# The first blocks behind three layer norms multiply tokens not yet normed

## The edit

The first four blocks of fox and of MLA and the first three of S5 multiply the raw tokens times the norm's weight, split into high and low as each raw tile appears under the output blocks of the mixer before. The weight and the bias are two more columns of the operand (258 instead of 256), so that a block yields the product with the weighted tokens, with the weight and with the bias. On the way out VectorE computes (mean * weight column - product) * root, and ScalarE takes it with scale -1 and the bias column as its bias. The last step of the mean is issued after six tiles of the first raw block. The later blocks use the normed tokens as before. In MLA the four gate blocks z come first, ahead of the latents. In fox these four blocks no longer use the wide form.

```diff
@@ -46,6 +46,7 @@
 
 QUARTERED = 4
 LEAD = dict(gate_in1=2, fox_in=3, mla_in=3, s5_in=2, s5_glu=4)
+OPEN = dict(fox_in=4, mla_in=4, s5_in=3)
 SSD_OUT_LEAD = 3
 EARLY_RING = 8
 LATE_RING = 4
...
 def mla_order():
 
-    out = [("lat", i) for i in range(8)] + [("k_pe", 0)] + [("z", h) for h in range(4)]
+    out = [("z", h) for h in range(4)] + [("lat", i) for i in range(8)] + [("k_pe", 0)]
     out += [("q_pe", i) for i in range(8)]
     for h in range(0, MLA_HEADS, 2):
         out += [("q", h), ("q", h + 1), ("k", h), ("k", h + 1), ("v", h), ("z", 4 + h // 2)]
...
-def by_halves(units, n):
-
-    return [pair[i] for i in range(2) for pair in units[:n]] + [u for pair in units[n:] for u in pair]
+def by_halves(units, n, whole=0):
+
+    rest = units[whole:]
+    return [u for pair in units[:whole] for u in pair] + [pair[i] for i in range(2) for pair in rest[:n]] \
+        + [u for pair in rest[n:] for u in pair]
 
 
 def sequence():
...
             units = [[first[name] + 2 * b, first[name] + 2 * b + 1] for b in BLOCK_ORDER[name]]
-            out += [("split", u) for u in by_halves(units, LEAD[name])]
+            out += [("split", u) for u in by_halves(units, LEAD[name], OPEN.get(name, 0))]
             continue
         if name == "ssd_out":
...
@@ -539,6 +544,10 @@
             unit_at[0] = tile // UNIT_TILES
             slots = len(blocks)
             opened = before.opened if before else 0
+            n_raw = before.n_raw if before else 0
+            if n_raw:
+                before.raw_blocks = blocks[:n_raw]
+                before.raw_ends = [n + 1 for n in ends[:n_raw]]
             if behind:
                 behind.attach(out_at, [b for b in blocks[out_at:] if b])
 
...
@@ -605,11 +614,13 @@
                 dve.reduce_sum(norm_root[:, :], block.both.rearrange("p v t -> p t v"), AX_X).then_inc(halves_added, 1)
 
             def taken_by(g, taker):
-                return isinstance(blocks[g], Block) and blocks[g].taker == taker
+                return g >= n_raw and isinstance(blocks[g], Block) and blocks[g].taker == taker
...
             def scalar(act):
                 if opened:
                     before.open_scalar(act, lambda n: split_hi(act, n0 + n))
+                elif n_raw:
+                    before.begin_scalar(act, lambda n: split_hi(act, n0 + n))
                 elif before:
                     before.begin_scalar(act, lambda i: split_hi(act, n0 + AHEAD + (i >= 3) + (i >= 5)))
                 for g in range(opened, slots):
...
@@ -976,17 +989,23 @@
 
 
 
-            def __init__(self, n, mean_bank, var_bank, out=True):
-
+            def __init__(self, n, mean_bank, var_bank, n_raw=0):
+
+                self.n, self.n_raw = n, n_raw
                 self.sums, self.var = [psum[mean_bank][:, i * T:i * T + T] for i in range(2)], psum[var_bank][:, 0:T]
                 self.d = at_work(f"ln_d{n}", [P, KT, T], 0)
-                self.half, self.mean, self.off = (at_work(f"ln_{name}{n}", [P, T], 48 + i)
+                self.half, self.mean, self.off = (at_work(f"ln_{name}{n}", [P, T], 49 + i)
                                                   for i, name in enumerate(("half", "mean", "off")))
-                self.acc = [at_work(f"ln_acc{n}_{i}", [P, T], 51 + i) for i in range(2)]
+                self.acc = [at_work(f"ln_acc{n}_{i}", [P, T], 52 + i) for i in range(2)]
+                self.shifts = at_work(f"ln_shifts{n}", [P, 8], 54)
+                if n_raw:
+                    self.raw = at_work(f"ln_raw{n}", [P, 2, KT, T + 2], 16, F32R)
+                    self.raw_high, self.raw_low = signal("tiles_whole", KT + 1), signal("tiles_whole_too", KT + 1)
                 self.added, self.squares_added = signal("ln_added", 13), signal("ln_squares_added", 3)
                 self.half_summed, self.half_ready = signal("ln_half_summed", 1), signal("ln_half_ready", 1)
                 self.centred, self.squared = signal("ln_centred", KT), signal("tiles_squared", KT)
                 self.means, self.vars, self.spread = signal("ln_means", 1), signal("tiles_summed", 1), signal("ln_spread", 1)
+                self.raw_scaled = signal("ln_spread", n_raw)
                 self.rooted = signal("tiles_rooted", 1)
                 self.shifted, self.scaled = signal("ln_shifted", KT // 2), signal("tiles_scaled", KT // 2)
 
@@ -994,7 +1013,72 @@
                 self.affine([(xT[:, k:k + 2, :], [(param("ln_g", n * KT + i, n * KT + i + 1),
                                                    param("ln_b", n * KT + i, n * KT + i + 1), "act") for i in (k, k + 1)],
                               pair_of(act_hi, 0, k), pair_of(act_lo, 0, k)) for k in range(0, KT, 2)])
-                self.out = out
+                self.out = n_raw > 0
+
+            def weight(self, k):
+                return param("ln_g", self.n * KT + k, self.n * KT + k + 1)
+
+            def raw_columns_high(self, act):
+                act.wait_ge(taken["dve"], self.counts[0])
+                for i, name in enumerate(("ln_g", "ln_b")):
+                    one = act.activation(self.raw[:, 0, :, T + i], param(name, self.n * KT, self.n * KT + KT), ACT.Copy)
+                one.then_inc(self.raw_high.sem, 1)
+
+            def raw_columns_low(self, dve):
+                dve.wait_ge(self.raw_high.sem, self.raw_high.at(1))
+                for i, name in enumerate(("ln_g", "ln_b")):
+                    one = dve.tensor_tensor(self.raw[:, 1, :, T + i], param(name, self.n * KT, self.n * KT + KT),
+                                            self.raw[:, 0, :, T + i].bitcast(F32), ALU.subtract)
+                one.then_inc(self.raw_low.sem, 1)
+
+            def raw_split_high(self, act, k):
+                act.wait_ge(taken["dve"], self.counts[k])
+                act.activation(self.raw[:, 0, k, 0:T], xT[:, k, :], ACT.Copy, scale=self.weight(k)) \
+                   .then_inc(self.raw_high.sem, 1)
+
+            def raw_split_low(self, dve, k):
...
+                dve.wait_ge(self.raw_high.sem, self.raw_high.at(k + 2))
+                dve.scalar_tensor_tensor(out=self.raw[:, 1, k, 0:T], in0=xT[:, k, :], scalar=self.weight(k),
+                                         in1=self.raw[:, 0, k, 0:T].bitcast(F32), op0=ALU.mult, op1=ALU.subtract) \
+                   .then_inc(self.raw_low.sem, 1)
+
+            def raw_rhs(self, kk, part, w):
+                return self.raw[:, part, kk, 0:w]
+
+            def raw_wait(self, pe, kk):
+
+                if kk == 0:
+                    pe.wait_ge(taken["dve"], self.counts[KT - 2])
+                if kk == 6:
+                    self.finish_sums(pe)
+                pe.wait_ge(self.raw_low.sem, self.raw_low.at(kk + 2))
+
+            def raw_block(self, take, place, bias=None):
+
+                return Block(KT, T + 2, self.raw_rhs, take, place=place, bias=bias)
+
+            def raw_scale(self, dve, j):
+
+                ordered = order["vector"]
+                block, rest = self.raw_blocks[j], (self.half, self.off)[j % 2][:, :]
+                dve.wait_ge(multiplied, self.raw_ends[j])
+                if j >= 2:
+                    dve.wait_ge(taken["act"], self.raw_blocks[j - 2].count)
+                shift = self.shifts[:, j:j + 1]
+                if block.bias is None:
+                    dve.tensor_copy(shift, block.bank[:, T + 1:T + 2])
+                else:
+                    dve.tensor_tensor(shift, block.bank[:, T + 1:T + 2], block.bias, ALU.add)
+                dve.scalar_tensor_tensor(out=rest, in0=self.mean[:, :], scalar=block.bank[:, T:T + 1],
+                                         in1=block.bank[:, 0:T], op0=ALU.mult, op1=ALU.subtract).then_inc(ordered.sem, 1)
+                dve.wait_ge(ordered.sem, ordered.step())
+                dve.tensor_tensor(rest, rest, norm_root[:, :], ALU.mult).then_inc(self.raw_scaled.sem, 1)
+
+            def raw_take(self, act, j):
+
+                act.wait_ge(self.raw_scaled.sem, self.raw_scaled.at(j + 1))
+                self.raw_blocks[j].take(act, (self.half, self.off)[j % 2][:, :], self.shifts[:, j:j + 1]) \
+                    .then_inc(taken["act"], 1)
 
             def sum(self, pe, half):
                 pe.wait_ge(self.added.sem, self.added.at((7, 13)[half]))
...
@@ -1049,6 +1133,10 @@
                     self.square(act, *self.at[r - 1])
                 if r == 15:
                     self.square(act, *self.at[15])
+                if r == 1 and self.n_raw:
+                    self.raw_columns_high(act)
+                if 1 <= r < KT and self.n_raw:
+                    self.raw_split_high(act, r - 1)
 
             def centre(self, dve, a, end):
                 dve.wait_ge(self.half_ready.sem, self.half_ready.at(1))
@@ -1060,8 +1148,16 @@
             def vector(self, dve, r):
                 if r in self.at:
                     self.centre(dve, *self.at[r])
+                if r == 1 and self.n_raw:
+                    self.raw_columns_low(dve)
+                if 1 <= r < KT and self.n_raw:
```

(133 more changed lines are left out.)

1 line of the change is left out of this document (added).

## What the kernel has to compute

```python
def layer_norm(x, g, b):
    xf = x.astype(jnp.float32)
    mu = jnp.mean(xf, -1, keepdims=True)
    var = jnp.mean(jnp.square(xf - mu), -1, keepdims=True)
    return ((xf - mu) * lax.rsqrt(var + LN_EPS) * g.astype(jnp.float32) + b.astype(jnp.float32)).astype(x.dtype)
...
def fox_mixer(h, w_in, f_bias, w_out):
    ...
    q, k, v, z, f = jnp.split(h @ w_in, [W, 2 * W, 3 * W, 4 * W], axis=-1)
    ...
def mla_mixer(h, positions, w_in, q_norm, kv_norm, w_q_up, w_kv_up, w_out):
    ...
    q_lat, kv_lat, k_pe, z = jnp.split(h @ w_in, [MLA_Q_RANK, MLA_Q_RANK + MLA_KV_RANK, MLA_Q_RANK + MLA_KV_RANK + MLA_ROPE], axis=-1)
    ...
def s5_mixer(h, w_in, lam_re, lam_im, log_step, b_re, b_im, c_re, c_im, d_skip, w_glu, b_glu, w_out):
    ...
    u, z = jnp.split(h @ w_in, 2, axis=-1)
    ...
def second_block(x, positions, ln_g, ln_b, ...):
    h = x
    for i in range(DEPTH_2):
        ...
        h = layer_norm(ALPHA * h + out.astype(h.dtype), ln_g[i], ln_b[i])
    return h
```

## The kernel as it stood

| what | value |
|---|---|
| time, median of 3 runs | 3478.27 us (3469.82 to 3486.32) |
| profiled execution, span | 3481.7 us |
| TensorE products, busy | 3318.7 us, 95% |
| VectorE busy | 2240.0 us, 64% |
| ScalarE busy | 1839.3 us, 53% |
| last statistics of the norms ahead of fox and S5 begin (L1066) | 2086.56 and 3008.48 us |
| one centring operation of VectorE, 128x256 (L1056) | 0.42 us |
| 2090 to 2112 us, behind the first norm: granted TensorE clock, share of full | 0.69 |
| 2160 to 2400 us: the same | 1.00 |

### Its profile

The page is one execution under the profiler, slowest core; times in us unless marked ns, Lnnn a source line. Parts: engine busy times, 40 slices in busy tenths (PEclk is TensorE's granted clock), DMA queues, the critical chain, the costliest instruction groups (busy, mean ns, idle before and its releaser), DMA issues.

```text
span 3481.7 us, 55238 instructions
## 1 busy us (share of the span) xinstructions
PE 3318.7 (95%) x22787; PEld 2952.9 (85%) x22787; DVE 2240.0 (64%) x3060; ACT 1839.3 (53%) x2892; POOL 475.0 (14%) x739
## 2 busy tenths in 40 slices
PE   7999999999899999999999998999998999899997
PEld 3588888888688999999999887888888998799996
DVE  3587777642545456676666667666666555799866
ACT  2344434232456745777676345555536564678644
POOL 0010011101000000000000012777220000222002
PEclk9999999999999999999999999999999999999999
DMA  9754456642233555555554554666554434455454
GB/s 359 250 182 163 171 194 216 230 139 97 76 126 133 169 178 194 181 181 176 187 181 154 174 182 167 208 206 202 180 181 141 140 130 161 156 170 168 159 180 148
DMA packets 174889, 608.45 MB, mean 175 GB/s; under 512 B 21840, under 2 KB 21872, under 8 KB 172848
## 3 DMA queue, kind: packets, MB, share of 16 engines
q1 hardware_dynamic: 145440, 495.54, 42.0%
q0 software_dynamic: 28624, 107.29, 9.0%
q10 hardware_dynamic: 576, 2.10, 0.2%
HBM read 596.27 MB, written 8.57 MB: 174 GB/s over the span
## 4 chain that ended last, share of the span: by engine, by line
PE 76%; DVE 8%; ACT 7%; DMA 6%; issue 3%; SPq 0%; ACTq 0%; DVEq 0%
PE psum_all L573 21%; PE psum_all L569 16%; PE psum_all L571 16%; PE psum_all L566 11%; DMA raw<-in_stream 5%; ACT w_hi L496 2%; DVE w_lo L503 2%; DMA mod_early<-in_stream 1%; PE psum_all L832 1%; PE psum_all L1480 1%; ACT ssd_seg L2208 1%; DVE xT L855 1%; PE psum_all L1450 1%; PE psum_all L731 1%; DVE ln_d L1056 1%
## 5 line engine op out<-in xcount | busy, mean ns | idle before, releaser
L573 PE MATMUL psum_all<-act_parts,w_lo 128*128 128x256 f32 (+1 forms) x6704 | 2014.1, 300 | 0.0
L503 DVE TENSOR_TENSOR w_lo<-raw,w_hi 128x1024 fp32r<-128x1024 f32 x866 | 1067.1, 1246 | 880.1 <-ACT w_hi L496 879.2
L569 PE MATMUL psum_all<-act_parts,w_hi 128*128 128x256 f32 (+1 forms) x4464 | 1413.0, 317 | 43.6 <-DVE act_parts L952 33.9
L571 PE MATMUL psum_all<-act_parts,w_hi 128*128 128x256 f32 (+1 forms) x4464 | 1383.4, 310 | 0.0
L496 ACT ACTIVATE w_hi<-raw 128x1024 fp32r<-128x1024 f32 x866 | 907.9, 1056 | 809.1 <-DMA raw<-in_stream 806.9
L573 PEld LDWEIGHTS psum_all<-act_parts,w_lo 128*128 128x128 f32 x6704 | 1287.4, 192 | 43.0
L569 PEld LDWEIGHTS psum_all<-act_parts,w_hi 128*128 128x128 f32 x4464 | 861.2, 193 | 115.4 <-issue 51.6
L571 PEld LDWEIGHTS psum_all<-act_parts,w_hi 128*128 128x128 f32 x4464 | 861.8, 193 | 43.9 <-issue 3.4
L566 PE MATMUL psum_all<-act_parts,w_hi 128*128 128x512 f32 x2240 | 803.3, 402 | 29.1 <-DVE w_lo L503 15.6
L566 PEld LDWEIGHTS psum_all<-act_parts,w_hi 128*128 128x128 f32 x2240 | 424.7, 190 | 137.5 <-issue 24.8
L855 DVE SCALAR_TENSOR_TENSOR xT<-mod_late,small,xT 128x1024 f32<-128x1024 f32 x210 | 256.5, 1279 | 2.9 <-DMA mod_late<-in_stream 0.6
(11 more groups left out here) (488 smaller groups left out, 3422.8 us busy)
## 6 DMA issues: line engine op xcount, KB each, us to landing
raw<-in_stream SPq DMA_DIRECT2D x858, 512.0 KB, 3.3
mod_late<-in_stream POOLq DMA_DIRECT2D x128, 512.0 KB, 4.4
mod_early<-in_stream SPq DMA_DIRECT2D x128, 256.0 KB, 6.5
ssd_seg<-acs_rows POOLq DMA_DIRECT2D x8, 1536.0 KB, 7.0
s_matrices<-s5p_made POOLq DMA_DIRECT2D x16, 384.0 KB, 3.9
raw<-in_stream SPq DMA_DIRECT2D x16, 256.0 KB, 4.7
s_made<-s_matrices POOLq DMA_DIRECT2D x16, 256.0 KB, 3.0
xT<-in_x SPq DMA_DIRECT2D x1, 2048.0 KB, 10.2
```

Of the source, the lines that this page charges most:

```text
L503: dve.tensor_tensor(w_lo[:, n % RING, :], raw[:, n % RING, :], w_hi[:, n % RING, :].bitcast(F32), ALU.subtract).then_inc(lo_ready, 1)
L569: pe.matmul(sums, w_hi[:, n % RING, cols], block.rhs(kk, HIGH, block.width), start=(kk == 0), stop=False)
L571: pe.matmul(sums, w_hi[:, n % RING, cols], block.rhs(kk, LOW, block.width), start=False, stop=False)
L573: last = pe.matmul(sums, w_lo[:, n % RING, cols], block.rhs(kk, HIGH, block.width), start=False, stop=(kk == block.kt - 1))
```

## Expected

It took TensorE's waits and low clock behind the three layer norms as the loss to remove: 3478 - 37 (waits and clock) + 9 (low weights running out) = 3450 us, range 3433 to 3467 with 8 chances in 10.

## On the chip

The edit cost 0.87% of the run time.

The changed kernel takes 3506.03 us (median of 4 runs, 3496.25 to 3511.19) against 3478.31 us before: ratio 1.0087, 95% interval 1.0064 to 1.011. It is slower, by about 30 us by the ratio (22 to 38), where 28 us less were forecast. The profiled spans are 3507.4 and 3481.7 us.

What follows compares the result with a forecast made beforehand.

Steps and rivals of the forecast that it cites:

- The wait and the low clock: Behind each norm TensorE waits, then runs at low clock: about 12.3 us each, three about 37 us, to be saved.
- I expect TensorE to run out of low weights once, near the tenth unit, for about 3 us a boundary: 9 us given back: Behind each norm, VectorE's weight splitting leaves TensorE short once, about 3 us; 9 us of the gain lost in all.
- taking out a raw block: On the way out of each raw block, VectorE does three added operations of about 0.42 us, 1.3 us a block.
- The strongest way to the other side: VectorE paces some 40 us behind each norm: no wait won, added work costs 20 us, 3498 us; slower had 0.08.

## Review

### Why the prediction was wrong

**Main cause.** The change made the kernel slower by about 30 us (ratio 1.0087) instead of 28 us faster. Nothing is won behind any norm, because the normed tokens come 17.8 us later (last low part 39.45 us after the last statistics begin, 21.65 us before): VectorE waits 8.3 us in the norm's loop, where it and ScalarE take turns, and has more weight splits and the raw blocks to work off ahead of the last low part. Two side effects then make the loss: MLA's new order (a step of 11.7 us behind its latents) and S5's side work behind the longer norm (14.3 us). With only ScalarE's weight splits moved one token pair earlier, all work left as it is, the kernel came to a ratio of 1.0008: the turn-taking alone is worth about 27 us. The step for MLA's order is still in that kernel, and half of S5's.

**The wait and the low clock, 37 us for three norms: right in size, as far as the runs show.** TensorE ran through the first half of fox's raw blocks without a wait, at a granted clock of 1.00, and the kernel was 12.9 us ahead behind the first norm while they ran, where 12.3 us per norm had been summed up. It did not keep them.

**"I expect TensorE to run out of low weights once, near the tenth unit, for about 3 us a boundary: 9 us given back": the step that failed.** All of it was given back. Behind the first norm TensorE waited for low weights seven times, 9.6 us in all, and by the end of VectorE's n-th weight split of 866 the kernel was 12.9 us ahead of the one before at the 470th and 3.0 us behind at the 500th: 15.9 us where 3 us were foreseen. I had summed VectorE's busy time and compared it with TensorE's; the work itself was not underpriced (taking out a raw block keeps VectorE 0.9 us, where 1.3 us were foreseen). But the loop passes a pair of token tiles and a weight unit to and fro between two engines, each of which works strictly in its own order: 5.37 us a round, of which VectorE works 3.9 us and then waits 1.43 us for a high part that stands behind a token pair in ScalarE's order. In the kernel with ScalarE's splits earlier a round takes 3.87 us, VectorE's 8.3 us of waits for high parts are gone, and the kernel is 6.5 us ahead at the 500th split.

The Trainium skill, PSUM — Partial Sum Buffer, section "Engine vs sequencer instructions", says that the queues of ScalarE, VectorE and GpSimd are strict FIFO. The trace agrees: ScalarE stood 12.1 us before L947, which applies the norm's weight and bias, between 2090 and 2126 us, and the weight splits behind it came no sooner.

Even without the turn-taking the 3 us were too few. Of 12.8 us the kernel with ScalarE's splits earlier gave back 6.3 us: its rounds of 3.87 us hold no wait of VectorE and are longer than the 2.9 us in which TensorE uses up a weight unit, and TensorE still waited 5.5 us for low weights behind the first norm.

**The strongest way to the other side, "VectorE, not the missing tokens, sets the pace", with 3498 us: near in time, in mechanism half of it.** VectorE was busy 26.56 of 35 us from 2091 to 2126 us, not full, and its work was the same in the kernel that was 27 us faster; so its work is not what cost those 27 us. But without the turn-taking the normed tokens still came 10.0 us later than before, and about 9 us of that is VectorE's work (five more weight splits ahead of the last low part and three raw blocks taken out; an estimate from their durations, not tested alone).

**MLA's order was not priced.** The prediction said nothing of the gate blocks z being moved ahead of the latents. Before, four blocks of 5.8 us each (two units) stood between the latents and what needs their norm and rotation. With the new order, and no raw blocks, the kernel was slower by 0.6% (0.4 to 0.8%, some 20 us), and TensorE waited 4.1 us for the rotated key and 2.5 us for squares and root where it had waited for nothing; with the low clock behind these waits (0.66) the step was 11.2 us. Not all of the 20 us is the order: in that kernel VectorE also makes its weight splits behind the norm's loop instead of in it, which took about 2 us at each of the three norms, 6 us in all. No run has the new order alone without that.

**S5's side work was not priced.** TensorE has the second widening (the transposition of S5's next input matrix) in its order right behind the first raw blocks and half a block, and stood 9.3 us before it, because ScalarE takes the first widened tile only when it is done with the norm; the granted clock fell to 0.66 and then 0.50 (3040 to 3060 us). The banks, which hold the sums of a block, cost 5.6 us more: the first later block waits until a raw block has been taken out of its bank. With the side work two slots later the step was 5.6 us instead of 14.3 us, but the bunched last steps cost 19 us at the end of the stage, so the whole time did not fall. A placement that saves both was not tried.

**What stays open.** With raw blocks in fox alone the kernel was slower by 0.05 to 0.45%. Of the 5.4 us by which its trace is behind at the end, 3.6 us arise behind the second and third norm, where it has no raw blocks but its weight splits come behind the norm's loop; whether the raw blocks themselves win or lose a little there, the 1.8 us that are left do not say. Nor was a kernel tried with fewer weight splits ahead of the last low part, which would test VectorE's share of the delay.

### What to carry to other kernels

Work that fills a wait is worth its length only if what was waited for still comes at the same time; draw the loop that makes it, engine by engine and in order, and take the length of a round from the dependences between the engines, not from the busy time of one of them. Where two in-order engines alternate, put work whose inputs are already there (here the weights' high parts) ahead of work that waits for the other engine: that one edit was worth 27 us with no engine doing less. When blocks are reordered for one norm's sake, look for what they were hiding before: a chain without slack shows no wait in the profile of the kernel before. And when a part of a change is tested alone, read the whole loop that it leaves: here switching the raw blocks off also moved the weight splits, some 2 us a norm.
